# Row sums of squares with the squares as the stationary operand: a three-block kernel on one Trainium2 core

### What does this kernel compute?

```python
def l2_normalize(x):
    return x * lax.rsqrt(jnp.sum(x * x, -1, keepdims=True) + L2_EPS)
...
    q = jnp.repeat(l2_normalize(q), rep, axis=2) * (GDN_HEAD_DIM ** -0.5)
    k = jnp.repeat(l2_normalize(k), rep, axis=2) * mask
...
    o = rms_norm(o, norm_w) * jax.nn.silu(z)
```

### Which lines change?

Squares and ones change places. For head k and each of the three token tiles (16, 128 and 128 tokens, `TILES`) the squares of that tile are the stationary operand and one column of `ones` moves, so that a head gives one column in each of three groups of 16 columns of bank 4, tokens on partitions. That is 48 matmuls for 16 heads in place of 16. Root and reciprocal run on these columns (`rcol`), the root in six small activations in use 0 (scale and eps differ between q and k heads, and now lie along the free axis) and in three in use 1, the reciprocal in two. PE then transposes the three groups into bank 5, and DVE copies the 16 by 272 rows into `rrow`, where the readers find them as before. In use 0 the transposes stand ahead of product 21 and the copy after DVE's taps of product 20; in use 1 the transposes stand between the two products of the first slab of `gdn_z`. The uses 2 and 3 of `rown_act`, `rown_dve` and `rown_pe` stay as they are.

```diff
@@ -593,6 +593,42 @@
 
 
         rrow = sb("rrow", [HV, 2, T])
+        rcol = sb("rcol", [P, 2, 3 * HV])
+        q_eps = sb("q_eps", [P, 1])
+
+        def row_column_pe(pe, k, squares):
+
+            for c, (t0, n) in enumerate(TILES):
+                mm = pe.matmul(ps[4][0:n, c * HV + k:c * HV + k + 1], squares[:, t0:t0 + n], ones[:, 0:1], start=True, stop=True)
+            return mm
+
+        def row_column_act(act, use, parts):
+
+            act.wait_ge(*S.at("rown_pe", "sums", use))
+            S.begin("rown_act")
+            for c, (t0, n) in enumerate(TILES):
+                for lo, hi, scale, eps in parts:
+                    at = slice(c * HV + lo, c * HV + hi)
+                    ins = act.activation(rcol[0:n, 1, at], ps[4][0:n, at], ACT.Sqrt, bias=eps[0:n, :], scale=scale)
+            S.inc(ins, "rown_act", "root")
+
+        def row_column_dve(dve, use):
+            dve.wait_ge(*S.at("rown_act", "root", use))
+            for c, (t0, n) in ((0, TILES[0]), (1, (0, P))):
+                at = slice(0, HV) if c == 0 else slice(HV, 3 * HV)
+                ins = dve.reciprocal(rcol[0:n, 0, at], rcol[0:n, 1, at])
+            ins.then_inc(S.sem("row_columns"), 1)
+
+        def row_turn_pe(pe, use):
+            pe.wait_ge(S.sem("row_columns"), use + 1)
+            for c, (t0, n) in enumerate(TILES):
+                mm = pe.transpose(ps[5][0:HV, t0:t0 + n], rcol[0:n, 0, c * HV:(c + 1) * HV], ident[0:n, 0:n])
+            mm.then_inc(S.sem("rows_turned"), 1)
+
+        def row_copy_dve(dve, use):
+            S.begin("rown_dve")
+            dve.wait_ge(S.sem("rows_turned"), use + 1)
+            S.inc(dve.tensor_copy(rrow[:, 0, :], ps[5][0:HV, 0:T]), "rown_dve", "rows")
 
         def rown_squares(act, squares):
             for src, dst in squares:
@@ -820,7 +856,7 @@
                 elif slab == 5:
                     rows_exp_act(act)
                 elif slab == 10:
-                    rown_act(act, 0, [], T, 16, cn("l2_scale")[0:16, :], cn("l2_eps"), table=False)
+                    row_column_act(act, 0, ((0, HQ, float(P), q_eps), (HQ, HV, 1.0, cn("eps"))))
                     first_decay_act(act)
             each_product(act, "gdn_qkv", 1, project, split="hi", late=silu, lag=2, between=beside)
 
@@ -834,7 +870,9 @@
                     S.inc(dve.scalar_tensor_tensor(out=y, in0=r[:, t:t + T], scalar=gdn_taps[:, un.u, t:t + 1], in1=y,
                                                    op0=ALU.mult, op1=ALU.add), "qkv_dve")
                 if un.u == 19:
-                    rown_dve(dve, 0, T, 16)
+                    row_column_dve(dve, 0)
+                elif un.u == 20:
+                    row_copy_dve(dve, 0)
                     first_lengths_dve(dve)
                 elif un.u == 22:
                     first_keys_dve(dve)
@@ -866,10 +904,12 @@
                 pe.wait_ge(consts_in, 16)
             for k in (k for k in range(16) if min(max(8, k + 6), 20) == u):
                 pe.wait_ge(S.sem("rown_squares"), k + 1)
-                mm = pe.matmul(ps[4][0:16, 0:T], cn("row_of", 15 - k, 16), sqh[:, k, :], start=(k == 0), stop=(k == 15))
+                mm = row_column_pe(pe, k, sqh[:, k, :])
                 if k == 15:
                     S.begin("rown_pe")
                     S.inc(mm, "rown_pe", "sums")
+            if u == 21:
+                row_turn_pe(pe, 0)
             if u == 23:
                 first_lengths_pe(pe)
             elif u == 25:
@@ -2591,7 +2631,7 @@
             act.preload_act_table(ACT.Sqrt)
             act.wait_ge(S.sem("meta_in"), 16)
             act.wait_ge(S.sem("group_out"), 1)
-            act.wait_ge(S.sem("early_consts"), 2)
+            act.wait_ge(S.sem("early_consts"), 3)
             for k in range(DB):
                 act.wait_ge(x_in[k // (DB // 2)], 16)
                 square(act, k, hs[:, k, :], T)
@@ -2615,7 +2655,8 @@
             rown_squares(act, [(qkv[:, 16:32, :], osq)])
             prepare(act, "hi", "gdn_z")
             split_act(act, 1, a, A_HI, 8, T)
-            rown_act(act, 1, [], T, 16, 1.0 / P, cn("eps"))
+            act.preload_act_table(ACT.Sqrt)
+            row_column_act(act, 1, ((0, HV, 1.0 / P, cn("eps")),))
             gate_act(act)
             evac_mix_act(act, "gdn_out", T)
             for layer in range(2):
@@ -2694,6 +2735,7 @@
         def _(dve):
             dve.memset(ones_early, 1.0).then_inc(S.sem("early_consts"), 1)
             dve.memset(eps_early, EPS).then_inc(S.sem("early_consts"), 1)
+            dve.memset(q_eps[:, :], P * EPS).then_inc(S.sem("early_consts"), 1)
             for i in range(BANKS):
                 dve.memset(rs[:, 0, 4 * i:4 * i + 4], 0.0).then_inc(bank_free[i], 1)
 
@@ -2737,7 +2779,8 @@
             scan_dve(dve)
             prepare(dve, "lo", "gdn_z")
             split_dve(dve, 1, a, A_HI, A_LO, 8, T)
-            rown_dve(dve, 1, T, 16)
+            row_column_dve(dve, 1)
+            row_copy_dve(dve, 1)
             gate_dve(dve)
             each_product(dve, "gdn_out", 1, nothing, turns=0, split="lo", end="hold")
             for layer in range(2):
@@ -2841,8 +2884,13 @@
                       inside=lambda slab, part: qkv_pe(pe, 2 * slab + part))
             scan_pe(pe)
             pe.wait_ge(S.sem("group_out"), GROUPS + 1)
-            rown_pe(pe, 1, lambda k: osq[:, k, :], 16, 1, T, 16)
-            stream_pe(pe, "gdn_z", a_parts(1, T), T)
+            S.begin("rown_pe")
+            pe.wait_ge(S.sem("rown_squares"), 17)
+            for k in range(HV):
+                mm = row_column_pe(pe, k, osq[:, k, :])
+            S.inc(mm, "rown_pe", "sums")
+            stream_pe(pe, "gdn_z", a_parts(1, T), T, between=lambda slab: None,
+                      inside=lambda slab, part: row_turn_pe(pe, 1) if slab == 0 and part == 1 else None)
             stream_pe(pe, "gdn_out", split_input(pe, O_HI, O_LO, T, by_step(pe, 2, per=2)), T)
             for layer in range(2):
                 if layer:
```

### What does the profiler show before the change?

One profiled execution on the slowest core, in us unless ns is written; L12 is line 12 of the kernel. 1 busy time (PEld: TensorE's weight loads), 2 busy tenths in 40 slices (PEclk: granted clock), 3 DMA queues, 4 the chain that ended last, 5 costly groups with the idle time before them and its releaser, 6 DMA issues.

```text
span 1642.0 us, 33837 instructions
## 1 busy us (share of the span) xinstructions
PE 1577.3 (96%) x14025; PEld 1496.1 (91%) x14025; DVE 1062.7 (65%) x1531; ACT 799.3 (49%) x1202; POOL 382.8 (23%) x384
## 2 busy tenths in 40 slices
PE   6999999899999999999999999999999898899998
PEld 6898998789899998978999999999996798899998
DVE  6785565473888737566888476665565765666653
ACT  7773333554555546545555453444533246364432
POOL 0014442003166420012465326220000000212210
PEclk9998999999999999999999999999999999999999
DMA  7462220344355454622554565545623532545543
GB/s 273 148 207 79 54 55 3 148 164 156 126 179 171 147 184 152 208 77 84 188 184 145 188 203 190 203 139 195 225 103 129 206 124 95 192 158 201 184 163 113
DMA packets 42508, 252.19 MB, mean 154 GB/s; under 512 B 5616, under 2 KB 7776, under 8 KB 20384
## 3 DMA queue, kind: packets, MB, share of 16 engines
q1 hardware_dynamic: 38416, 233.20, 41.7%
q0 software_dynamic: 3984, 17.46, 3.8%
HBM read 249.47 MB, written 1.17 MB: 153 GB/s over the span
## 4 chain that ended last, share of the span: by engine, by line
PE 78%; DVE 8%; issue 7%; ACT 5%; DMA 2%; POOL 0%; SPq 0%; ACTq 0%; DVEq 0%; POOLq 0%
PE bank L424 22%; PE bank L425 21%; PE bank L426 21%; PE bank L1248 3%; DVE w_lo L297 2%; ACT w_hi L294 1%; DVE rs L579 1%; DMA sq<-rows_scratch_q 1%; ACT work L2451 1%; PE bank L626 1%; PE bank L442 1%; DVE mix L585 1%; PE bank L1418 0%; PE bank L443 0%; PE bank L444 0%
## 5 line engine op out<-in xcount | busy, mean ns | idle before, releaser
L424 PE MATMUL bank<-work_r,w_hi 128*128 128x256 f32 (+2 forms) x3248 | 926.4, 285 | 17.2 <-DVE w_lo L297 7.9
L425 PE MATMUL bank<-work_r,w_hi 128*128 128x256 f32 (+2 forms) x3248 | 918.9, 283 | 0.0
L426 PE MATMUL bank<-work_r,w_lo 128*128 128x256 f32 (+2 forms) x3248 | 918.1, 283 | 0.0
L297 DVE TENSOR_TENSOR w_lo<-ring,w_hi 128x2048 fp32r<-128x2048 f32 (+2 forms) x233 | 497.4, 2135 | 324.0 <-ACT w_hi L294 323.9
L424 PEld LDWEIGHTS bank<-work_r,w_hi 128*128 128x128 f32 x3248 | 616.6, 190 | 30.6 <-DVE w_lo L297 12.7
L294 ACT ACTIVATE w_hi<-ring 128x2048 fp32r<-128x2048 f32 (+2 forms) x233 | 408.4, 1753 | 463.2 <-PE bank L426 463.1
L426 PEld LDWEIGHTS bank<-work_r,w_lo 128*128 128x128 f32 x3248 | 616.7, 190 | 0.0
L425 PEld LDWEIGHTS bank<-work_r,w_hi 128*128 128x128 f32 x3248 | 615.9, 190 | 0.3
L1631 POOL TENSOR_TENSOR work<-work 128x272 f32<-128x272 f32 (+1 forms) x44 | 92.7, 2108 | 136.7 <-ACT work L1593 136.7
L535 POOL TENSOR_TENSOR sq<-sq 128x256 f32<-128x256 f32 (+2 forms) x36 | 57.5, 1599 | 250.2 <-ACT sq L513 249.4
L1619 DVE SCALAR_TENSOR_TENSOR work<-work,params_sb 128x272 f32<-128x272 f32 (+1 forms) x176 | 99.1, 604 | 5.2 <-DVE work L1619 0.3
(11 more groups left out here) (449 smaller groups left out, 1744.6 us busy)
## 6 DMA issues: line engine op xcount, KB each, us to landing
ring<-in_stream SPq DMA_DIRECT2D x166, 1024.0 KB, 4.9
ring<-in_stream SPq DMA_DIRECT2D x64, 704.0 KB, 4.1
ring<-in_stream SPq DMA_DIRECT2D x10, 768.0 KB, 4.3
work<-rows_scratch POOLq DMA_DIRECT2D x12, 512.0 KB, 5.5
work<-rows_scratch POOLq DMA_DIRECT2D x4, 544.0 KB, 6.2
work<-rows_scratch_o POOLq DMA_DIRECT2D x1, 2176.0 KB, 8.9
ring<-in_stream SPq DMA_DIRECT2D x3, 512.0 KB, 7.2
work<-rows_scratch_m POOLq DMA_DIRECT2D x1, 1088.0 KB, 7.4
```

Of the source, the lines that this page charges most:

```text
L297: eng.tensor_tensor(w_lo[:, slot, 0:size], raw_w, w_hi[:, slot, 0:size].bitcast(F32), ALU.subtract).then_inc(lo_done, 1)
L424: pe.matmul(out, w_hi[:, slot, at:at + P], hi, start=first, stop=False)
L425: pe.matmul(out, w_hi[:, slot, at:at + P], lo, start=False, stop=False)
L426: mm = pe.matmul(out, w_lo[:, slot, at:at + P], hi, start=False, stop=last)
```

### What were the times without the change?

| what | value |
|---|---|
| median of 3 runs | 1652.88 us |
| profiled execution, first to last instruction (its span) | 1642.0 us |
| that execution's own time: the span and, around it, start and end | about 1652.9 us (10.9 us around the span) |
| PE busy | 1577.3 us, 96% of the span |
| PE weight loads busy | 1496.1 us |
| DVE busy | 1062.7 us, 65% |
| ACT busy | 799.3 us, 49% |
| POOL busy | 382.8 us, 23% |
| DMA | 252.19 MB, mean 154 GB/s |

### Did it help?

Run time went up by 0.78%.

The changed kernel takes 1660.44 us (median of 12 runs, 1653.77 to 1666.15) where the kernel before, on the same chip, takes 1649.04 us (12 runs): ratio 1.0078, 95% interval 1.0059 to 1.0096, so 9.7 to 15.8 us slower, with 11.4 between the medians. The profiled execution has a span of 1659.8 us.

The account below looks back on a forecast made before the run. The prediction took TensorE, busy 96% of the span, to bound the kernel. Its terms, 1.3 + 2.1 + 0.4 + 5.2 + 1.9 + 0.5 + 0.1 = 11.5 us, on 1652.9 gave 1664.4 us, range 1656.6 to 1667.5.

Parts of the forecast that it names:

- The visits, +1.3: Use 0: nine single head sums and one double between products cost more when turned, +1.3 us on the path.
- The wait, +2.1: Ahead of product 21: PE stands still until DVE's reciprocals are done, +2.1 us.
- The transposes, +0.4 and +0.5: Turning the sums back into rows costs +0.4 us in use 0 and +0.5 us in use 1.
- The clock in use 1: Clock stays at 0.50 through all 96 passes, +5.2 us, and into the start of `gdn_z`, +1.9 us.
- The rows on their way to HBM, +0.1: Use 1: the later rows delay DVE's `w_lo` for slab 3 of `gdn_z`, +0.1 us.
- the visits at 8, 9 and 10 as hidden: Sums ahead of products 8 to 10 lie beside longer ACT and DVE work; not hidden, they would add 0.4 us.
- The rival on the wait: Product 21's wait also costs the clock, +1.6 us, giving 1666.0 us; chance 0.2, within the forecast's case.
- a second such place early in the projection: Another wait that costs the clock, early in the projection, bringing the total to 1667.5 us.
- the clock returns in the burst: Use 1: full-partition loads count as work, the clock rises within the burst; total 1658.1 us, chance 0.24.
- the loads run at the transposes' rate: Turned sums: a 128-column load takes 0.07 us and the clock returns; total 1653.0 us, chance 0.07.

Follow-up runs that it names:

- e3: The changed kernel with use 0's transposes ahead of product 22 instead of product 21; 1663.38 us, ratio 1.0087 to the kernel before.
- e5: The changed kernel with 128 columns of ones moving instead of one in use 1's sums; ratio 1.0062 to the kernel before.
- e7: The changed kernel with nine throwaway products of 272 moving columns ahead of use 1's burst; ratio 1.0053 to the kernel before.
- e6: The changed kernel with use 1's matmuls ordered by token tile, all 16 heads of one tile in a row; ratio 1.0075 to the kernel before.
- e1: The changed kernel with use 1 put back to the old code, so only use 0 is turned; 1652.24 us, ratio 1.0034 to the kernel before.
- e9: Use 0 of the change alone, one head ahead of each of products 8, 9 and 10, transposes ahead of product 22; ratio 1.0016 to the kernel before.
- e10: The changed kernel, one head ahead of each of products 8 to 10, transposes ahead of 22, use 1 in tile order behind nine throwaway products; ratio 1.0024.
- e11: The changed kernel with two throwaway 272-column products among the heads ahead of product 8 and transposes ahead of product 22; 1660.85 us, ratio 1.0085.

### Why was the prediction right, and where it was not?

That the total came so near (+11.5 predicted, +11.4 between the medians) is luck in part: the visits were too dear by 1.0, the burst too cheap by 2.5, and 1.6 us at product 8 were missed, so that the stretches add up to +14.6. What was right is the mechanism of the wait and of the clock in use 1, which carry most of the sum.

1. **The visits, +1.3: too dear.** A single visit went up by 0.02 us and not by 0.13; products 11 to 20 by 0.3 in all. Two sizes missed, against each other. From the start of the sums to that of the product is 95.31 - 94.04 = 1.27 us in the double visit and 0.60 in the single one before it (90.30 to 90.90), so a further head is 0.67 us, where "2 x 0.03 + 4 x 0.112 = 0.51 us" has no term for the changes of width (item 4). The changing over, "0.30 us" carried over from the wide sums and "another 0.09" on top, is 0.78 - 0.67 = 0.11 us.
2. **The wait, +2.1: right,** 2.0 us of standing, released by DVE's reciprocals as forecast. Both ends, 98.4 and 100.35, lie 1.5 us later than forecast, chiefly by the fall of the clock at product 8. e3 shows that it is a matter of place: one product later it is gone.
3. **The transposes, +0.4 and +0.5: right.** 0.25 us at their place plus 0.1 on the next product in use 0; 9.41 - 8.99 = 0.4 in use 1, in e5, where the clock takes no part.
4. **The clock in use 1: right in kind; the head mis-sized.** The clock stayed at 0.50 through the burst and 4.3 us into `gdn_z`, whose part was +2.0 for +1.9. By the rule of the Trainium skill (TensorE: Matmul & The Clock Gate, section Why this matters for your kernels), to keep TensorE continuously busy, it should have risen: it did not with PE busy 15.00 of 15.00 us, and in e7 it fell with PE busy 3.50 of 3.50. The term failed at "a head 4 x 0.212 + 2 x 0.03 = 0.91": the rate 0.212 is what the trace has for passes of one width in a row (0.21), but the changes between 16 and 128 stationary columns were put at nothing. A head took 17.33 / 16 = 1.08 us. With them taken out, in e6, the burst is 14.70 us where 14.6 was forecast. So +7.7 in place of +5.2.
5. **The rows on their way to HBM, +0.1.** Products 3 to 15 of `gdn_z` grew by 0.6 (38.48 to 39.07). But e1 and e9, with use 1 as before, take 39.13 and 39.20 us there, as long as the changed kernel. The 0.6 is not shown to be the change's.
6. **Missed: the clock ahead of product 9, +1.6.** The sum had the visits at 8, 9 and 10 as hidden. Their time is; their effect on the clock is not. The rival on the wait named "a second such place early in the projection", but as the effect of a wait, and a wait was there before too, the longer one. The traces show it by the passes: with three wide heads ahead of product 8 the clock was kept in all five traces, with narrow ones (three, in e9 and e10 one) it was lost in all eight, and in e11, narrow ones with wide passes among them, it was kept.

The rival "the clock returns in the burst" is refuted by the burst's window; "the loads run at the transposes' rate" by passes 0.11 us apart at 1.00 and 0.21 at 0.50.

### What carries over to other kernels?

In this kernel, which side of a matmul moves also decided what the clock did: a reduction turned so that one column moves cost its loads, and then the passes behind it ran at half clock too. When costing a row of small passes, take the rate from passes of one width and add a term for each change of width; order the loop so that the width changes once. Work that is hidden beside a wait may still be what holds the clock there, so "off the critical path" isn't "free to make thin".

### What was not expected of the hardware?

- Passes with one moving column lose a clock already granted, with PE busy 3.50 of 3.50 us (e7); with 128 moving columns and the same loads it comes back (e5).
- A change between 16 and 128 stationary columns within a burst costs 0.16 us a head at 0.50 (e6), and as much at 1.00: 0.67 us a head in e7 against the forecast's 0.51 without it.
- PE stood 0.50 and 0.40 us ahead of product 8 in the kernel before and kept the clock; with one-column sums it stood 0.19 and 0.30 us and lost it.
- The wait of 2.0 us at product 21 cost the clock in one trace of five (e7) for the same instructions. What decides that stays open; so does why the clock fell 1.6 us into e10's burst and 3.5 us into e7's. e10 has its 32 passes with 16 stationary columns in a row at the start, e7 has them spread; no run separated that from chance.
